# Attention output product of a two-layer decoder as seven block products instead of eight

### What does this kernel compute?

```python
def mla_mixer(h, positions, w_in, ..., w_o):
    ...
    o = causal_block_attention(q, k, v.astype(jnp.float32))   # 512 x (8 heads x 128)
    return o.astype(h.dtype) @ w_o                            # 512 x 1024 times 1024 x 1024

# layer 1
x = x + mla_mixer(rms_norm(x, od_norm[j]), positions, ...)
x = x + hierarchical_moe(rms_norm(x, ffn_norm[layer]), ...)   # 64 experts, top 2 per token
```

### Which lines change?

The output product is done by Strassen's scheme on halves: tokens are split into chunks (0, 3) and (1, 2), heads into 0 to 3 and 4 to 7, output columns into two halves. Seven products of two tiles each, with sums over four blocks, replace eight tiles with sums over eight. Five sums of weight quarters (128x2048) and two sums of attention-output quarters (128x1024) are made by GpSimd, three more of the latter by VectorE. VectorE adds or subtracts product tiles into `x` 24 times instead of 8. The norm goes through the chunks in the order 1, 2, 0, 3, and the first expert loads are put in another order and behind other products. Cut to its core:

```diff
+        SEQ = 3 * [tuple(range(TC))] + [(1, 2, 0, 3)]
...
         def odd_outproj_vector():
-            for n in range(8):
-                V.wait_ge(s_op, EVEN_OPS + n + 1)
-                xs = x[:, n // 2, (n % 2) * 512:(n % 2 + 1) * 512]
-                V.tensor_tensor(xs, ps[:, n, :], xs, ALU.add).then_inc(s_xr, 1)
-
-                if n in (2, 4, 6):
-                    norm_rows(3, n // 2 - 1)
+            count, done = [ADDED[-1][1]], {}
+
+            def add(i, c, row, half, op=ALU.add):
+                chunk = CHUNKS[row][c]
+                V.wait_ge(s_op, EVEN_OPS + 2 * i + c + 1)
+                xs = x[:, chunk, half * 512:(half + 1) * 512]
+                if (chunk, half) in done:
+                    V.wait_ge(s_xa, done[chunk, half])
+                V.tensor_tensor(xs, xs, ps[:, 2 * (i % 4) + c, :], op).then_inc(s_xa, 1)
...
+            V.wait_ge(s_oe, H * TC // 2)
+            V.tensor_tensor(f21_22, y21, y22, ALU.add).then_inc(s_ops, 1)
+            V.tensor_tensor(f11_22, y11, y22, ALU.add).then_inc(s_ops, 1)
+            for c in range(2):
+                add(0, c, 0, 1)
+                add(0, c, 1, 1)
+            for c in range(2):
+                add(1, c, 0, 0, ALU.subtract)
+                add(1, c, 0, 1)
+            V.tensor_tensor(f12_22, y12, y22, ALU.subtract).then_inc(s_ops, 1)
...
+            for c in range(2):
+                add(5, c, 0, 0)
+                add(5, c, 1, 1)
+                complete()
+            norm_rows(3, 0)
+            norm_rows(3, 1)
+            for c in range(2):
+                add(6, c, 0, 0)
+                complete()
+            norm_rows(3, 2)
             norm_vector(3, [0])
             norm_rows(3, 3)
             norm_vector(3, [1, 2, 3])
...
-                    if n < 2:
-                        TE.wait_ge(s_ex, H * TC - 3 + n)
-                        TE.wait_ge(s_oe, OUT_AT[0])
-                        out_product(n)
+                    if n == 0:
+                        TE.wait_ge(s_osum, 1)
+                        out_quarter(0, y11, v12)
+                    if n == 1:
+                        TE.wait_ge(s_osum, 2)
+                        out_quarter(1, f11_12, v22)
+            TE.wait_ge(s_osum, 3)
+            TE.wait_ge(s_pte, H * TC)
+            out_quarter(2, f21_11, e11_12)
             TE.wait_ge(s_oe, H * TC // 2)
-            TE.wait_ge(s_ex, H * TC)
-            for n in range(2, 8):
-                out_product(n)
+            out_quarter(3, y22, e21_11)
+            TE.wait_ge(s_ops, 8)
+            out_quarter(4, f21_22, v11)
+            TE.wait_ge(s_ops, 9)
+            out_quarter(5, f11_22, e11_22)
+            TE.wait_ge(s_ops, 10)
+            out_quarter(6, f12_22, v21)
...
+        def out_quarter(i, rows, weights):
+
+            for c in range(2):
+                if i < 2:
+                    TE.wait_ge(s_ex, H * TC - 3 + 2 * i + c)
+                if i >= 4:
+                    TE.wait_ge(s_xa, OADDED[i - 4][c])
+                for k in range(4):
+                    last = TE.matmul(ps[:, 2 * (i % 4) + c, :], rows[:, k, c, :], weights[:, k, :],
+                                     start=k == 0, stop=k == 3)
+                last.then_inc(s_op, 1)
...
+        def odd_gpsimd():
+            for u in (s_q, s_qa):
+                G.wait_ge(u, len(UNITS))
+            for n in range(2):
+                G.wait_ge(s_wb[n], 32)
+            G.tensor_tensor(e11_12, v11, v12, ALU.add)
+            G.tensor_tensor(v12, v12, v22, ALU.subtract).then_inc(s_osum, 1)
+            G.tensor_tensor(e21_11, v21, v11, ALU.subtract)
+            G.tensor_tensor(e11_22, v11, v22, ALU.add)
+            G.tensor_tensor(v21, v21, v22, ALU.add)
+            G.wait_ge(s_oe, PAIRS.index((3, 3)) + 1)
+            G.tensor_tensor(f11_12, y11, y12, ALU.add).then_inc(s_osum, 1)
+            G.wait_ge(s_oe, PAIRS.index((2, 1)) + 1)
+            G.tensor_tensor(f21_11, y21, y11, ALU.subtract).then_inc(s_osum, 1)
...
             sp.wait_ge(s_sc, H * TC)
-            for e in range(3):
+            for e, d in ((0, 0), (2, 5)):
                 up_load(1, e)
-                down_load(1, (0, 4, 5)[e])
-            down_load(1, 1)
+                down_load(1, d)
+            sp.wait_ge(s_op, EVEN_OPS + 8)
+            up_load(1, 5)
+            up_load(1, 1)
+            sp.wait_ge(s_op, EVEN_OPS + 12)
+            down_load(1, 4)
             down_load(1, 2)
-            sp.wait_ge(s_op, EVEN_OPS + 3)
-            up_load(1, 5)
-            sp.wait_ge(s_op, EVEN_OPS + 8)
+            sp.wait_ge(s_op, EVEN_OPS + 14)
             up_load(1, 3)
             down_load(1, 6)
             up_load(1, 4)
+            down_load(1, 1)
             moe_sync(1)
```

More of the change, by code:

```diff
@@ L195, in nbank @@
         def nbank(n, c):
-            return 2 * ((0, 1, 2, 3), (0, 1, 3, 2), (0, 2, 1, 3), (0, 1, 2, 3))[n][c]
+            return 2 * ((0, 1, 2, 3), (0, 1, 3, 2), (0, 2, 1, 3), (0, 1, 3, 2))[n][c]
+        SEQ = 3 * [tuple(range(TC))] + [(1, 2, 0, 3)]
         def norm_sums(n):
-            for c in range(TC):
-                S.wait_ge(*xready[n](c))
+            for i, c in enumerate(SEQ[n]):
+                S.wait_ge(*xready[n](i))
                 S.activation(junk[n], x[:, c, :], ACT.Square, accum_out=ssq[:, c:c + 1]).then_inc(s_ssq, 1)
-                S.wait_ge(s_ssq, TC * n + c + 1)
+                S.wait_ge(s_ssq, TC * n + i + 1)
                 S.activation(root[:, c:c + 1], ssq[:, c:c + 1], ACT.Sqrt, bias=eps, scale=1.0 / D)\
@@ L208, in norm_scalar, with norm_rows @@
         def norm_scalar(n):
-            for c in range(TC):
-                S.wait_ge(s_tr, TC * n + c + 1)
+            for i, c in enumerate(SEQ[n]):
+                S.wait_ge(s_tr, TC * n + i + 1)
                 S.activation(hT[:, 0:4, c * P:(c + 1) * P],
-                             ps[:, nbank(n, c), :].rearrange("p (k t) -> p k t", k=4), ACT.Copy).then_inc(s_eva, 1)
-        def norm_rows(n, c):
-            V.wait_ge(s_root, TC * n + c + 1)
+                             ps[:, nbank(n, i), :].rearrange("p (k t) -> p k t", k=4), ACT.Copy).then_inc(s_eva, 1)
+        def norm_rows(n, i):
+            c = SEQ[n][i]
+            V.wait_ge(s_root, TC * n + i + 1)
             vlink(V.reciprocal(rstd[:, c:c + 1], root[:, c:c + 1]))
-            if c == 0:
+            if i == 0:
                 V.wait_ge(s_gain, 16 * (RANK[n] + 1))
@@ L223, in norm_vector @@
         def norm_vector(n, rows):
-            for c in rows:
-                V.wait_ge(s_tr, TC * n + c + 1)
+            for i in rows:
+                c = SEQ[n][i]
+                V.wait_ge(s_tr, TC * n + i + 1)
                 V.tensor_copy(hT[:, 4:8, c * P:(c + 1) * P],
-                              ps[:, nbank(n, c) + 1, :].rearrange("p (k t) -> p k t", k=4)).then_inc(s_evv, 1)
+                              ps[:, nbank(n, i) + 1, :].rearrange("p (k t) -> p k t", k=4)).then_inc(s_evv, 1)
         def norm_transposes(n, c):
@@ L231, in norm_transposes @@
             for k in range(KC):
-                last = TE.transpose(ps[:, nbank(n, c) + k // 4, (k % 4) * P:(k % 4 + 1) * P], h_block(c, k), ident)
+                last = TE.transpose(ps[:, nbank(n, c) + k // 4, (k % 4) * P:(k % 4 + 1) * P],
+                                    h_block(SEQ[n][c], k), ident)
             last.then_inc(s_tr, 1)
@@ L568, in odd_outproj_vector, with complete @@
         def odd_outproj_vector():
-            for n in range(8):
-                V.wait_ge(s_op, EVEN_OPS + n + 1)
-                xs = x[:, n // 2, (n % 2) * 512:(n % 2 + 1) * 512]
-                V.tensor_tensor(xs, ps[:, n, :], xs, ALU.add).then_inc(s_xr, 1)
-                if n in (2, 4, 6):
-                    norm_rows(3, n // 2 - 1)
+            count, done = [ADDED[-1][1]], {}
[6 more added lines that the diff above has]
+                V.tensor_tensor(xs, xs, ps[:, 2 * (i % 4) + c, :], op).then_inc(s_xa, 1)
+                count[0] += 1
+                done[chunk, half] = count[0]
+            def complete():
+                V.wait_ge(s_xa, count[0])
+                V.nop().then_inc(s_xr, 2)
+            V.wait_ge(s_oe, H * TC // 2)
[9 more added lines that the diff above has]
+            for c in range(2):
+                add(2, c, 1, 1)
+            for c in range(2):
+                add(3, c, 0, 0)
+                add(3, c, 1, 0)
+            for c in range(2):
+                add(4, c, 1, 0)
+                add(4, c, 1, 1, ALU.subtract)
+            for c in range(2):
+                add(5, c, 0, 0)
[3 more added lines that the diff above has]
+            norm_rows(3, 1)
+            for c in range(2):
+                add(6, c, 0, 0)
+                complete()
+            norm_rows(3, 2)
             norm_vector(3, [0])
@@ L1113, in odd_scores @@
                           start=False, stop=True).then_inc(s_sc, 1)
[L1115 to L1124, removed]
+        (v11, v21), (v12, v22) = [(w[:, 0:4, :], w[:, 4:KC, :]) for w in wout]
```

(25 more changed lines are left out.)

### What did one profiled run look like?

One profiled execution on the slowest core, in us unless ns is written; L12 is line 12 of the kernel. 1 busy time (PEld: TensorE's weight loads), 2 busy tenths in 40 slices (PEclk: granted clock), 3 DMA queues, 4 the chain that ended last, 5 costly groups with the idle time before them and its releaser, 6 DMA issues.

```text
span 1428.1 us, 16658 instructions
## 1 busy us (share of the span) xinstructions
PE 1204.8 (84%) x6392; PEld 551.2 (39%) x6392; DVE 633.8 (44%) x1221; ACT 256.3 (18%) x515; POOL 72.9 (5%) x75
## 2 busy tenths in 40 slices
PE   6989999795965976987999999998987867877887
PEld 5556455232322322332464566453332322322232
DVE  7999566452422322333316684253542322322342
ACT  5245121000000000000336653120000000000000
POOL 2013000000000000000000000000000000000000
PEclk9999999898987997998999999998998989988999
DMA  5100938999999999999510206368999999999995
GB/s 235 59 1 31 381 144 342 425 424 422 426 423 425 425 422 423 426 421 384 210 59 1 107 27 246 137 263 369 424 425 423 425 425 425 425 422 424 416 401 228
DMA packets 49314, 447.07 MB, mean 313 GB/s; under 512 B 8359, under 2 KB 8503, under 8 KB 15440
## 3 DMA queue, kind: packets, MB, share of 16 engines
q1 hardware_dynamic: 41184, 428.53, 72.2%
q0 software_dynamic: 6032, 11.09, 2.2%
q10 hardware_dynamic: 2016, 6.34, 1.1%
HBM read 449.49 MB, written 6.29 MB: 319 GB/s over the span
## 4 chain that ended last, share of the span: by engine, by line
PE 48%; DMA 40%; DVE 7%; issue 2%; ACT 1%; SPq 1%; DVEq 0%; POOLq 0%; ACTq 0%
DMA ring<-in_p_w 23%; PE ps L1767 18%; DMA region_a<-in_p_w 15%; PE ps L1122 4%; PE ps L460 3%; PE ps L1014 3%; PE ps L1034 2%; PE ps L1807 2%; PE ps L380 2%; PE ps L1038 2%; PE ps L1796 2%; DMA region_b<-hrow,blkidx 2%; PE ps L1108 1%; PE ps L1079 1%; DMA con<-in_p_const 1%
## 5 line engine op out<-in xcount | busy, mean ns | idle before, releaser
L1767 PE MATMUL ps<-ring,region_b 128*32 128x512 f32 (+1 forms) x1216 | 297.4, 667 | 81.7 <-DMA ring<-in_p_w 47.4
L1807 PE MATMUL ps<-region_b 128*128 128x512 f32 x544 | 242.5, 599 | 2.9 <-ACT region_b L1878 2.9
L1767 PE MATMUL ps<-wbuf,region_b 128*32 128x512 f32 x288 | 158.2, 712 | 65.0 <-DMA ring<-in_p_w 59.2
L1896 DVE TENSOR_TENSOR x<-ps,x 128x512 f32<-128x512 f32 x272 | 188.2, 692 | 54.9 <-PE ps L1807 51.6
L1907 DVE TENSOR_TENSOR scr<-scr,ps 128x256 f32<-128x256 f32 x36 | 15.2, 422 | 442.3 <-ACT scr L1871 442.3
L1767 PEld LDWEIGHTS ps<-ring,region_b 128*32 128x32 f32 (+1 forms) x1216 | 76.9, 127 | 226.5 <-issue 225.5
L1767 PE MATMUL ps<-extra,region_b 128*32 128x512 f32 x288 | 158.3, 712 | 0.0
L1807 PEld LDWEIGHTS ps<-region_b 128*128 128x128 f32 x544 | 100.6, 190 | 145.3 <-issue 138.8
L1767 PE MATMUL ps<-region_a,region_b 128*32 128x512 f32 x256 | 141.3, 716 | 0.0
L1796 PE MATMUL ps<-ring,scr 128*32 128x512 f32 x592 | 103.8, 599 | 12.8 <-DVE scr L1913 11.3
L1871 ACT ACTIVATE scr<-ps 128x256 f32<-128x256 f32 x36 | 13.8, 384 | 454.4 <-PE ps L1767 454.4
(11 more groups left out here) (340 smaller groups left out, 1560.2 us busy)
## 6 DMA issues: line engine op xcount, KB each, us to landing
ring<-in_p_w SPq DMA_DIRECT2D x72, 2048.0 KB, 24.3
ring<-in_p_w SPq DMA_DIRECT2D x74, 1024.0 KB, 23.9
wbuf<-in_p_w SPq DMA_DIRECT2D x18, 2048.0 KB, 21.4
extra<-in_p_w SPq DMA_DIRECT2D x18, 2048.0 KB, 25.6
wbuf<-in_p_w SPq DMA_DIRECT2D x36, 1024.0 KB, 26.9
region_a<-in_p_w SPq DMA_DIRECT2D x16, 2048.0 KB, 30.3
spare<-in_p_w SPq DMA_DIRECT2D x18, 1024.0 KB, 21.1
ring<-in_p_w SPq DMA_DIRECT2D x16, 512.0 KB, 14.5
```

The lines of the kernel that those rows point to most:

```text
L1767: last = TE.matmul(ps[r, 2, :], xtr[:, k, r], up_weights(UP_SLOT[t], k), start=k == 0, stop=k == KC - 1)
L1807: TE.matmul(ps[:, SUMS[i % 4], :], back[:, i // 2, :], yo[:, (i % 2) * 512:(i % 2 + 1) * 512], start=True, stop=True).then_inc(s_cb, 1)
L1896: V.tensor_tensor(xs, ps[:, SUMS[i % 4], :], xs, ALU.add).then_inc(s_ca, 1)
```

### How long did it take before?

| | before |
|---|---|
| median of 3 (us) | 1429.02 (1428.4 to 1430.03) |
| profiled execution, its own time (us) | 1430.03 |
| its span in the profile (us) | 1428.1 |
| PE busy | 1204.8 us, 84% |
| DVE busy | 633.8 us, 44% |
| ACT busy | 256.3 us, 18% |
| POOL busy | 72.9 us, 5% |
| DMA moved | 447.07 MB, mean 313 GB/s |

### Faster or slower?

About level: a run takes 0.43% more time than it did.

| | before | after |
|---|---|---|
| median of 5 (us) | 1430.03 (1428.4 to 1433.09) | 1436.09 (1435.74 to 1439.07) |
| profiled execution, its own time (us) | 1430.03 | 1435.74 |
| its span in the profile (us) | 1428.1 | 1433.5 |
| DVE busy (us, instructions) | 633.8, 1221 | 662.3, 1240 |
| POOL busy (us, instructions) | 72.9, 75 | 100.3, 82 |

The kernel became slower: the ratio is 1.0043, with a 95% interval of 1.0032 to 1.0055. The forecast was 1422.7 us.

What follows compares the result with a forecast made beforehand. TensorE was taken to bound the kernel where the change acts, with a MoE layer bound by weight transfers behind it. The sum was 1429.0 - 6.9 + 0.5 = about 1422.7 us, range 1420.5 to 1426.5.

Steps and rivals of the forecast that it cites:

- One of eight block products less: Output product, bound by TensorE: 56 instead of 64 tile products, 6.87 us less on the path.
- VectorE keeps up with 24 additions: Output product: 24 additions instead of 8 and three operand sums fit, as VectorE was busy 4.78 of 21 us.
- the tail from the last product to the router: Behind the output product: grows by about 0.5 us, since chunks 0 and 3 both complete behind the last product.
- The later weight preloads: Ahead of the MoE layer: about 6 MB take an estimated 15 us and still end before the first expert.
- an earlier start of the MoE layer: MoE layer, bound by weight transfers: an earlier start should move the end by the same amount.
- The sums ready by about 870 us: GpSimd beside the attention: five 2048-column sums, about 33 us from near 835; products using them begin at 874 to 892.
- the window of 840 to 866 us: Attention in the kernel before: VectorE busy 21.14 of 26 us, read as room beside the GpSimd sums.
- The step that failed: Attention: the GpSimd sums run beside it, with no term for them in the forecast sum.
- the way to the slow side: Attention: GpSimd sums slow VectorE's SBUF work by half for 40 us, some 10 us stall, about 1432 us; slower: 0.06.
- The 512-column sum read from the kernel before: GpSimd: 1.68 us for a 512-column sum, from which five 2048-column sums were put at about 33 us.

### Why was the prediction wrong?

The main cause: the change gives GpSimd five sums of weight quarters, each of 128x2048, which take 4.5 to 4.7 us apiece, and VectorE's plain scaling of a head's probabilities, SBUF to SBUF, does not get through until the sum that is running ends. Five sums in a row let five scalings through, of 2.6 to 3.75 us instead of 0.29 to 0.49 us. TensorE waits for each scaled head, and the stretch from the last query projection to the first output product, in which the attention lies, became 16.7 us longer (88.43 us instead of 71.73), against 7.6 us that the shorter product gave back. With the five sums added to the kernel before, written to buffers that nobody reads, it took 1446.26 us instead of 1429.69. With the sums cut into 256-column pieces, the changed kernel took 1423.64 us instead of 1436.09, and with the sums left long and the scaling in a form that also writes a row sum, 1423.79 us.

The Trainium skill (SBUF, Who interferes with whom) says that VectorE and GpSimd share a pair of SBUF ports, which whoever issues first holds for its whole instruction; that a `tensor_scalar` can enter a mode that needs the pair, but not in the form that also writes out its accumulator; and that an instruction with at most one SBUF input outside these modes does not contend. This case's traces agree: 3.24 us for the plain 128x128 scaling beside a sum, 0.346 us for the form with a row sum, 0.69 us for the maximum that reads PSUM, as without a sum.

Point by point:

- One of eight block products less, 6.87 us. Right: from the first to the last product it took 51.42 us instead of 59.05, which is 7.63 us less; of that, 0.48 us is a wait for the last attention output, which no longer stands in the way.
- VectorE keeps up with 24 additions, and the tail from the last product to the router grows by 0.5 us. Right: from the last product to the first expert product it took 29.33 us instead of 28.91.
- The later weight preloads don't hold up the first expert, and an earlier start of the MoE layer moves the end. Right: with the sums in pieces the first expert product began at 955.76 us instead of 962.40, and that kernel's span was 1419.9 us instead of 1428.1. Its 1423.64 us lie in the forecast range of 1420.5 to 1426.5, so what was forecast of the rest held.
- The sums ready by about 870 us, 33 us in all from 835 us. They were quicker (22.7 us) and earlier (822.3 to 845.0 us), and TensorE waited for none of them. Most of them lay ahead of the window of 840 to 866 us from which VectorE's idle share was read.
- The step that failed: the sums on GpSimd were put at no cost to the attention. A slowing of VectorE beside GpSimd was seen and named as the way to the slow side, at half speed for 40 us, with 10 us of stall and 1432 us in all, and then set aside because VectorE idles 4.86 of 26 us there. The runs showed no half speed: most of VectorE's instructions kept their length beside a sum, and the one that scales a head stood still. The five sums cost 15.3 of the 16.7 us: without them the stretch took 73.13 us. That the price of 1432 us came near is luck. An idle share can absorb a slowing in proportion; it can't absorb an instruction that stands for up to 3.75 us on a chain where each head needs it. The measure was not VectorE's idle time but the length of one GpSimd instruction against the time between two heads: before, 14 scalings in 22.8 us, so one in 1.63 us. By that measure five sums of 4.55 us should cost 5 x (4.55 - 1.63) = 14.6 us, an estimate; 15.3 us were measured. With the sums held back until they ran in the window that was read for the forecast, where 13 scalings had taken 26 us, the same estimate is 5 x (4.57 - 2.0) = 12.9 us; 13.2 us were measured. Both measured figures hold some loss of TensorE's clock as well (next paragraph).

Two parts of the 16.7 us are TensorE's clock. Between 822.3 and 845.1 us TensorE was busy for 11.26 us, before for 22.23; between 845.1 and 850 us the granted clock was then 0.57, and the first group of 16 matmuls took twice as long, as at 1.2 GHz instead of 2.4. The chains of the kernels before, after and with the sums in pieces:

```profile
833.59 1.83 PE ps L1079 x16
...
845.65 3.64 PE ps L1121 x16
...
834.06 1.85 PE ps L1121 x16
```

These 1.8 us follow from the waits and are part of the 15.3, since with the sums in pieces the same group took 1.85 us. About 1.1 us more went at 818 us, ahead of the sums, where the granted clock between 800 and 820 us was 0.88 instead of 0.97; without any weight sum it was 0.89, so that part is not theirs.

### What carries over to other kernels?

Before work is moved to an "idle" GpSimd, look at which VectorE instructions run beside it. Here a fast SBUF-to-SBUF form of VectorE (the plain tensor-by-scalar product) was on the critical chain, and one of them got through for each GpSimd sum of 4.5 us, where one had got through in 1.6 us before, whatever the engines' idle shares said. Two remedies measured the same here: cut the GpSimd work into short instructions (0.73 to 0.77 us each), or put the VectorE instruction into a form that does not wait, even if that form is slower by itself. When VectorE's busy time stays and its instruction count falls (21.70 us with 27 instead of 20.20 us with 72), suspect that the busy time is waiting, as it was here.

### What did the runs show of the hardware that was not expected?

- A GpSimd sum of 2048 columns took 4.50 us, 2.2 ns a column, and the 256-column one 0.73 to 0.77 us, 2.8 to 3.0 ns a column. The 512-column sum read from the kernel before, at 1.68 us, overstated the long one by half: it was the mean of four that took 1.28 to 2.06 us, and the one of 1.28 us had no VectorE instruction beside it. The Trainium skill (GPSIMD Engine Reference, Performance versus the Vector engine) has 4497 ns for a float32 `tensor_tensor` sum with N=2048, and the trace agrees at 4.50 us.
- The wait goes both ways, but GpSimd lost little here. In the changed kernel the two long sums that began while a 128x512 scaling got through took 4.68 and 4.69 us; the two that began beside a 128x128 one took 4.49 and 4.50 us, and the first, with none to let through, 4.50 us. In the form with a row sum, which does not wait, all five took 4.52 to 4.54 us.
- The plain scaling is not the only form that waits. In the kernel before, next to those 512-column sums, VectorE's product of two SBUF tiles took 0.67 us without a sum beside it and 1.71 us with one, ending 0.55 us after the sum (start us, us, instruction):

```profile
135.18 0.67 DVE L671 TENSOR_TENSOR ring<-ring 128x512 f32<-128x512 f32 x1
...
136.12 2.06 POOL L915 TENSOR_TENSOR region_b<-ring,region_b 128x512 f32<-128x512 f32 x1 [8.70 <-ACT region_b L645]
...
137.02 1.71 DVE L671 TENSOR_TENSOR ring<-ring 128x512 f32<-128x512 f32 x1
```

No run tests this form apart. But the trace from which the forecast was made already had a VectorE instruction ending late behind a GpSimd sum, beside the very sums whose price was read.
